# The inverse root of a norm applied behind the up-projection by VectorE, and a split made by GpSimd

### What does this kernel compute?

```python
def _rms(x, g):
    xf = x.astype(jnp.float32)
    y = xf * lax.rsqrt(jnp.mean(xf * xf, axis=-1, keepdims=True) + EPS)
    return (y * g.astype(jnp.float32)).astype(x.dtype)

def _conv_ffn(h, prev, w_in, cw, cb, w_out):
    S = h.shape[1]
    up = jnp.concatenate([prev.astype(h.dtype), h @ w_in], axis=1)
    c = cb + up[:, 0:S] * cw[0]
    for j in range(1, CONV_W):
        c = c + up[:, j:j + S] * cw[j]
    a, b = jnp.split(c, 2, axis=-1)
    return (jax.nn.silu(a) * b) @ w_out, up[:, S:]
...
    return x + y, new          # y = _conv_ffn(_rms(x, w["norm2_g"]), ...)
```

### What was edited?

ScalarE now makes the rounded part of h from x and the gain alone, and VectorE its rest, without the inverse root. The root and the inverse are made beside the first matmuls, and the inverse is multiplied in when the result of the up-projection is copied from PSUM to `up`; this copy goes from ScalarE to VectorE (`take_up`), while ScalarE still copies the two state columns. The subtraction of the gated product's split goes from VectorE to GpSimd, behind the save of the convolution's state.

```diff
             def _(pool):
-                norm.pool_low(pool)
-                def save(i):
+                def save(i, par):
                     for q in range(4):
...
                         pool.tensor_copy(conv_st[:, :, :, bass.ds(c, 1)], src.unsqueeze(3)).then_inc(S.st_saved, 1)
+                        if q % 2:
+                            pool.wait_ge(S.act_hi, 2 * i + q // 2 + 1)
+                            pool.tensor_tensor(act_lo[:, par, q // 2, :], prod[:, :], act_hi[:, par, q // 2, :].bitcast(F32),
+                                               ALU.subtract).then_inc(S.act_lo, 1)
...
             def _(pe):
-                norm.mean(pe)
+                mean(0)
+                mean(1)
                 pe.wait_ge(S.lo_done, 2)
                 for k in range(KC):
-                    norm.wait_low(pe, k)
+                    pe.wait_ge(S.norm_lo, k + 1)
+                    if k == 2:
+                        pe.wait_ge(S.norm_root, 1)
+                        mean(2)
...
             def _(act):
                 def chunk(i, j):
-                    act.wait_ge(S.up_done, 4 * i + j + 1)
                     if not (kind(i) == "first" and j < 2):
                         act.wait_ge(S.conv_done, 4 * i + j - 1)
-                        act.wait_ge(S.st_saved, 4 * i + j - 1)
-                    act.copy(up[:, b, 2:2 + 2 * BAND].rearrange("p (t c) -> p t c", c=BAND), ps[:, s0:s0 + 2, 0:BAND])
-                    act.copy(up[:, b, 2 + 2 * BAND:2 + SEQ], ps[:, s0 + 2, 0:SEQ - 2 * BAND])
...
-                norm.roots(act)
+                def high_x(k):
+                    act.mul(h_hi[:, k, :], x_t[:, k, :], cols[:, 0, gain0 + k:gain0 + k + 1]).then_inc(S.norm_hi, 1)
+                high_x(0)
                 split(0, 0)
                 split(0, 1)
-                for k in range(KC):
-                    norm.high(act, k)
+                high_x(1)
+                root(0)
+                root(1)
+                for k in range(2, KC):
+                    high_x(k)
+                root(2)
...
             def _(dve):
+                def take_up(i, j):
+                    b = j % 2
+                    s0 = 3 * b
+                    dve.wait_ge(S.up_done, 4 * i + j + 1)
+                    if not (kind(i) == "first" and j < 2):
+                        dve.wait_ge(S.conv_done, 4 * i + j - 1)
+                        dve.wait_ge(S.st_saved, 4 * i + j - 1)
+                    dve.tensor_tensor(up[:, b, 2:2 + 2 * BAND].rearrange("p (t c) -> p t c", c=BAND), ps[:, s0:s0 + 2, 0:BAND],
+                                      rinv[:, 0:2 * BAND].rearrange("p (t c) -> p t c", c=BAND), ALU.mult)
+                    dve.tensor_tensor(up[:, b, 2 + 2 * BAND:2 + SEQ], ps[:, s0 + 2, 0:SEQ - 2 * BAND], rinv[:, 2 * BAND:SEQ], ALU.mult)
+                    dve.tensor_tensor(up[:, b, SEQ + 4:UPC], ps[:, s0 + 2, SEQ - 2 * BAND:BAND], rinv[:, SEQ:T], ALU.mult
+                                      ).then_inc(S.up_copied, 1)
...
-                def low(i, par, j):
-                    q = j // 2
-                    dve.wait_ge(S.act_hi, 2 * i + q + 1)
-                    dve.tensor_tensor(act_lo[:, par, q, :], prod[:, :], act_hi[:, par, q, :].bitcast(F32), ALU.subtract).then_inc(S.act_lo, 1)
...
                 def body(i, par):
                     for j in range(4):
+                        take_up(i, j)
                         ahead(i, j, split)
...
-                            low(i, par, j)
...
-                norm.inverses(dve)
+                low_x(0)
                 split(0, 0)
                 split(0, 1)
-                norm.scaled(dve)
+                for k in range(1, KC):
+                    low_x(k)
+                dve.wait_ge(S.norm_root, BANDS)
+                dve.reciprocal(rinv[:, :], rinv[:, :]).then_inc(S.norm_inv, 1)
+                dve.wait_ge(S.norm_inv, 1)
```

More of the change, by code:

```diff
@@ L193, in build_program @@
         st_saved = sem("st_saved")
+        st_in = sem("st_in")
         x_ready = sem("x_ready")
@@ L1781, in ffn_block @@
         sq = up_flat[:, 0:2 * T].rearrange("p (b c) -> p b c", c=T)
+        st_t = w.take("st_t", [2 * FC * 2, 2, P])
         w = Region(R_V + 4 * T, R_W)
         prod = w.take("prod", [P, T])
-        st_t = w.take("st_t", [2 * FC * 2, 2, P])
-        norm = Norm(2 * 2 * FC + 8, (6, 7, 5), Region(R_Q, R_V))
+        rinv = w.take("rinv", [P, T])
+        gain0 = 2 * 2 * FC + 8
+        mean_banks = (6, 7, 6)
         w_sem = (S.w_loaded0, S.w_loaded1)
@@ L1865, in save @@
                         pool.tensor_copy(conv_st[:, :, :, bass.ds(c, 1)], src.unsqueeze(3)).then_inc(S.st_saved, 1)
-                save(0)
-                with pool.Fori(1, FG) as i:
-                    save(i)
+                        if q % 2:
+                            pool.wait_ge(S.act_hi, 2 * i + q // 2 + 1)
+                            pool.tensor_tensor(act_lo[:, par, q // 2, :], prod[:, :], act_hi[:, par, q // 2, :].bitcast(F32),
+                                               ALU.subtract).then_inc(S.act_lo, 1)
+                save(0, 0)
+                with pool.Fori(0, FG // 2) as pair:
+                    save(2 * pair + 1, 1)
+                    save(2 * pair + 2, 0)
             @block.tensor
@@ L1915, in body, with mean @@
                         down(i, 1 - par)
-                norm.mean(pe)
+                def mean(b):
+                    pe.matmul(ps[:, mean_banks[b], 0:BAND], mean_w[:, :], sumsq[:, b * BAND:(b + 1) * BAND],
+                              start=True, stop=True).then_inc(S.norm_mean, 1)
+                mean(0)
+                mean(1)
                 pe.wait_ge(S.lo_done, 2)
                 for k in range(KC):
-                    norm.wait_low(pe, k)
+                    pe.wait_ge(S.norm_lo, k + 1)
+                    if k == 2:
+                        pe.wait_ge(S.norm_root, 1)
+                        mean(2)
                     for j in range(2):
@@ L1975, in chunk @@
                     c = b * FC + 2 * i + j // 2
-                    act.wait_ge(S.up_done, 4 * i + j + 1)
                     if not (kind(i) == "first" and j < 2):
                         act.wait_ge(S.conv_done, 4 * i + j - 1)
-                        act.wait_ge(S.st_saved, 4 * i + j - 1)
-                    act.copy(up[:, b, 2:2 + 2 * BAND].rearrange("p (t c) -> p t c", c=BAND), ps[:, s0:s0 + 2, 0:BAND])
-                    act.copy(up[:, b, 2 + 2 * BAND:2 + SEQ], ps[:, s0 + 2, 0:SEQ - 2 * BAND])
-                    act.copy(up[:, b, SEQ + 2:SEQ + 4], cols[:, 2, 0:4 * FC].rearrange("p (r c) -> p r c", c=2 * FC)[:, :, bass.ds(c, 1)].rearrange("p r c -> p (r c)"))
-                    act.copy(up[:, b, SEQ + 4:UPC], ps[:, s0 + 2, SEQ - 2 * BAND:BAND]).then_inc(S.up_copied, 1)
+                    act.copy(up[:, b, SEQ + 2:SEQ + 4], cols[:, 2, 0:4 * FC].rearrange("p (r c) -> p r c", c=2 * FC)[:, :, bass.ds(c, 1)].rearrange("p r c -> p (r c)")
+                             ).then_inc(S.st_in, 1)
+                    act.wait_ge(S.st_in, 4 * i + j + 1)
                     act.wait_ge(S.up_copied, 4 * i + j + 1)
@@ L2012, in body, with root @@
                         ahead(i, 5, split)
-                norm.roots(act)
+                def high_x(k):
+                    act.mul(h_hi[:, k, :], x_t[:, k, :], cols[:, 0, gain0 + k:gain0 + k + 1]).then_inc(S.norm_hi, 1)
+                def root(b):
+                    act.wait_ge(S.norm_mean, b + 1)
+                    act.activation(rinv[:, b * BAND:(b + 1) * BAND], ps[:, mean_banks[b], 0:BAND], ACT.Sqrt,
+                                   bias=eps_c[:, 0:1]).then_inc(S.norm_root, 1)
+                high_x(0)
                 split(0, 0)
                 split(0, 1)
-                for k in range(KC):
-                    norm.high(act, k)
+                high_x(1)
[4 more added lines that the diff above has]
+                root(2)
                 body(0, 0)
@@ L2093, in body, with low_x @@
                         ahead(i, 5, split)
-                norm.inverses(dve)
+                def low_x(k):
+                    dve.wait_ge(S.norm_hi, k + 1)
+                    dve.scalar_tensor_tensor(h_lo[:, k, :], x_t[:, k, :], cols[:, 0, gain0 + k:gain0 + k + 1],
+                                             h_hi[:, k, :].bitcast(F32), ALU.mult, ALU.subtract).then_inc(S.norm_lo, 1)
+                low_x(0)
                 split(0, 0)
                 split(0, 1)
-                norm.scaled(dve)
+                for k in range(1, KC):
[3 more added lines that the diff above has]
+                dve.wait_ge(S.norm_inv, 1)
                 body(0, 0)
```

### What did one profiled run look like?

How to read it: one execution, slowest core, us unless ns; L and a number is a source line. 1 busy time by engine, 2 the same in 40 slices (tenths; PEclk the granted TensorE clock), 3 DMA queues, 4 the chain that set the end, 5 groups by cost and what they waited for, 6 DMA issues and landing times. The chain is left out here.

```text
span 3340.3 us, 49479 instructions
## 1 busy us (share of the span) xinstructions
PE 2934.7 (88%) x19032; PEld 2721.1 (81%) x19032; DVE 1788.4 (54%) x2837; ACT 1333.8 (40%) x2759; POOL 164.7 (5%) x238
## 2 busy tenths in 40 slices
PE   5887788788899999999968877788898999999997
PEld 3785677478799999999957756676687999999997
DVE  5467664755554444544565586566436444544444
ACT  5557653542232233222245574455413332222233
POOL 0200011000000000000002000120001000000000
PEclk8898889798899999999978998797898999999999
DMA  4110101013111111111031101200301111111111
GB/s 173 51 39 15 33 13 53 8 47 117 32 51 51 45 39 51 39 48 48 20 121 58 34 10 32 51 16 9 135 26 51 49 41 51 39 45 51 45 45 60
DMA packets 185835, 162.17 MB, mean 49 GB/s; under 512 B 17272, under 2 KB 172408, under 8 KB 185080
## 3 DMA queue, kind: packets, MB, share of 16 engines
q1 hardware_dynamic: 185592, 158.82, 15.2%
HBM read 129.92 MB, written 29.06 MB: 48 GB/s over the span
## 5 line engine op out<-in xcount | busy, mean ns | idle before, releaser
L1568 PE MATMUL ps<-h_hi,w_hi 128*128 128x352 f32 x2496 | 546.0, 327 | 50.8 <-DVE h_lo L324 22.6
L1568 PE MATMUL ps<-h_hi,w_lo 128*128 128x352 f32 x2496 | 541.3, 324 | 0.0
L1568 PE MATMUL ps<-h_lo,w_hi 128*128 128x352 f32 x2496 | 541.3, 325 | 0.0
L1568 PEld LDWEIGHTS ps<-h_hi,w_hi 128*128 128x128 f32 x2496 | 428.4, 191 | 58.3 <-issue 44.0
L1568 PEld LDWEIGHTS ps<-h_hi,w_lo 128*128 128x128 f32 x2496 | 431.6, 189 | 0.0
L1568 PEld LDWEIGHTS ps<-h_lo,w_hi 128*128 128x128 f32 x2496 | 428.1, 189 | 0.0
L725 PE MATMUL ps<-w_hi,h_hi 128*128 128x256 f32 (+1 forms) x1152 | 337.2, 293 | 69.1 <-DVE w_lo L890 65.0
L2072 DVE TENSOR_TENSOR x_t<-ps,x_t 128x1056 f32<-128x1056 f32 x176 | 221.1, 1256 | 289.5 <-PE ps L1568 288.8
L2048 DVE SCALAR_TENSOR_TENSOR cv<-up,cols,cv 128x1058 f32<-128x1058 f32 x88 | 116.1, 1319 | 478.1 <-ACT cv L1987 478.1
L726 PE MATMUL ps<-w_lo,h_hi 128*128 128x256 f32 (+1 forms) x1152 | 332.6, 289 | 0.0
L727 PE MATMUL ps<-w_hi,h_lo 128*128 128x256 f32 (+1 forms) x1152 | 330.3, 287 | 0.0
(11 more groups left out here) (200 smaller groups left out, 4413.5 us busy)
## 6 DMA issues: line engine op xcount, KB each, us to landing
stage<-in_f_win SPq DMA_DIRECT2D x88, 512.0 KB, 3.8
stage<-in_f_wout SPq DMA_DIRECT2D x44, 512.0 KB, 3.7
stage<-in_w_in SPq DMA_DIRECT2D x64, 256.0 KB, 3.9
x_spill<-x_t SPq DMA_DIRECT2D x2, 4224.0 KB, 14.1
o_in<-o_spill SPq DMA_DIRECT2D x8, 1056.0 KB, 10.1
x_t<-x_spill SPq DMA_DIRECT2D x2, 4224.0 KB
stage<-in_w_o SPq DMA_DIRECT2D x16, 512.0 KB, 5.9
x_in<-in_x_prompt SPq DMA_DIRECT2D x1, 4096.0 KB, 13.6
```

What stands on the lines that cost most here:

```text
L1568: last = pe.matmul(ps[:, s0 + b, 0:BAND], lh, rh_[:, b * BAND:(b + 1) * BAND], start=(first_k and n == 0), stop=(last_k and n == 2))
```

### How fast was the old version?

| | us |
|---|---|
| median of 3 runs | 3335.66 |
| lowest and highest run | 3333.11, 3339.05 |
| profiled execution, its time | 3342.06 |
| profiled execution, its span | 3340.3 |
| TensorE matmul busy in the span | 2934.7 (88%) |
| VectorE busy | 1788.4 (54%) |
| ScalarE busy | 1333.8 (40%) |
| GpSimd busy | 164.7 (5%) |

### What did the forecast say?

The prediction took TensorE to bound the feed-forward loop. From 3335.7 us it added 53 us of recurring idle TensorE and subtracted 10 us for earlier starts, giving 3378 us, range 3360 to 3404 us.

### What happened to the run time?

The edit cost 2.3% of the run time.

The changed kernel takes 3415.27 us (median of 4 runs, 3410.24 to 3420.3), against 3337.36 us before in the same comparison: the ratio is 1.0233, 95% interval 1.0215 to 1.0251. It is 78 us slower.

What follows compares the result with a forecast made beforehand.

Steps and rivals of the forecast that it cites:

- TensorE bounds the loop: Feed-forward loop: TensorE is busy 669.89 of 673 us, so any wait is paid in full; relieving other engines brings nothing.
- the head of each layer's feed-forward block gains 5 us net: Ahead of the loop: TensorE starts 7 us earlier, less about 1 and 1.3 us; 5 us per layer, 10 in all.
- TensorE idles 2.65 us in each of 20 passes, 53 us: Before the down-projection: VectorE's second weight split stands behind unit 3's copy; 2.65 us idle per pass, 53 us lost.
- the forecast's case for the other side: Down-projection: split is ready before unit 3 ends, so only the earlier start counts, 3326 us; chance of faster 0.06.
- GpSimd's slower subtraction costs nothing: Loop: subtraction takes 2.44 us against VectorE's 1.25, but residual adds keep over 1 us of slack; counted as nothing.
- The clock: TensorE's clock at the gaps: a fall in each was considered, but left out of the 3378 us sum.
- side case: If TensorE's clock falls in each gap, the kernel takes about 3405 us instead of 3378; no separate chance given.

### Why the prediction missed

The main cause of the measured outcome is an order on VectorE, and the forecast named it; what failed is the price that it put on it. In each of 20 passes VectorE's new copy of the last up-projection unit out of PSUM stands ahead of its split of the second down-projection weight, and this copy waits for that unit itself. So TensorE, which needs the weight right after the unit, stands idle for 2.66 to 2.69 us, and behind 18 of these 20 gaps it then runs for some 3.3 us at about half its clock. A pass takes 74.59 us on average instead of 70.35 (layer 0, from the first down-projection to the last: 979.71 to 1650.98 us after, 982.88 to 1616.04 us before, nine passes each). With nothing changed but the split put ahead of the copy at that step, a pass took 70.35 us again and the kernel 3325.05 us, 0.9961 of the kernel before (0.9945 to 0.9977), where the change took 1.0233.

Point by point:

- That TensorE bounds the loop and any wait of it is paid in full: right. The loop of layer 0 lost 23.8 us of TensorE's busy time in 673 us (669.89 to 646.09).
- That the head of each layer's feed-forward block gains 5 us net: right, 5.07 and 4.94 us, with the first up-projection 7.0 us closer to the mean matmuls and a new wait of 1.22 us ahead of the third unit.
- That TensorE idles 2.65 us in each of 20 passes, 53 us: right in mechanism and nearly in size. The idle time ahead of the down-projections grew by 53.6 us, and the copies and the split measured 1.3 and 1.22 us. What a pass loses by the wait is a little more, 2.9 us, or 58 us in all: with the wait filled by useless matmuls, which keeps the gap and not the low clock, a pass took 73.26 us instead of 70.35.
- That with the split ready in time only the earlier start would count, 3326 us, the forecast's case for the other side: this is what the kernel with the split put first did, 3325.05 us.
- That GpSimd's slower subtraction costs nothing: right. Given back to VectorE, with the rest of the change kept, it left the kernel at 3413.43 us, and the residual add took 1256 ns with or without it.
- The clock: this step failed. The forecast put "If the clock falls in each gap, it becomes about 3405 us" beside the sum as a side case, and put it at nothing in the likeliest time of 3378 us, without a reason. It fell behind 18 of the 20 gaps. The 27 us of the side case, for which no working is given, was the right size: 1.33 us a pass on average, 27 us in all. With the wait filled by three useless matmuls the clock stayed at 1.00 over the loop and the kernel took 3383.44 us, 31.8 us less than the change: that is about the forecast's own 3378 us, a kernel that has the gaps and not the low clock.

The sum with what was measured: 58 us of wait and 27 us of clock lost in 20 passes, 10 us gained at the two heads, 75 us in all; 78 us were measured, with an interval of 72 to 84.

The kernel before could have told this price. At the end of each layer's loop it has one gap of nearly this length; this is the one of layer 0, which the prediction does not use:

```profile
1642.04 0.78 PE L1568 MATMUL ps<-act_hi,w_hi 128*128 128x352 f32 x3 [2.53 <-issue]
1642.62 1.08 PE L1568 MATMUL ps<-act_lo,w_hi 128*128 128x352 f32 x3
1643.50 1.08 PE L1568 MATMUL ps<-act_hi,w_lo 128*128 128x352 f32 x3
1644.38 1.08 PE L1568 MATMUL ps<-act_hi,w_hi 128*128 128x352 f32 x3
```

Behind 2.53 us of idle time the groups of three take 0.88 us from start to start instead of 0.48, as they do after the change. Not every gap has this price: in the changed kernel an idle time of 1.22 us ahead of the third unit of a layer's first pass left the groups at 0.48 us, and so did two of the 20 gaps of 2.66 to 2.69 us.

### What carries over to other kernels?

When an operation that waits for a unit is put into an in-order engine's program, look at what stands behind it there: if the bounding engine needs that next, the new wait and the work are both exposed, in every pass, even where the engine is idle half of the time. Price a new gap of TensorE from a gap of similar length in the trace at hand, with the slow matmuls behind it, and put that price into the sum; here they added half as much again to the idle time (27 us to 53.6). The remedy is often the order and no less work: the same instructions with one split issued first made the change 14 us faster than the kernel before, instead of 78 us slower.

### What did the runs show of the hardware that was not expected?

- More matmuls in a loop body can cost more than their own time. With 14 more matmuls in each pass, all in a wait, pauses of 1.70 to 1.97 us came inside the first unit at each turn of the loop, beside the 0.76 to 1.36 us that stood ahead of it; with 3 longer ones (6 records) in each pass only the latter were there (0.73 to 1.25 us). The Trainium skill, page "Runtime: NRT & Kernel Launch", section "Instruction fetch mechanics", says that a taken branch breaks the sequential prefetch of instructions; the pauses at the loop's turn agree with that, but no run here separates instruction fetch from other causes.
- A copy of 4 columns by GpSimd, the save of the convolution's state, took 1.02 us while VectorE was at its weight split (at 1052.89 us after the change), and ended 0.05 us behind the split; it took 0.19 us where VectorE's split had moved away (at 1048.66 us with the split first). This holds throughout: after the change all copies took 1.00 us or more, each beside a split, and with the split first the quarter that had no VectorE work beside them took 0.19 us. The other way round nothing was seen: VectorE's residual add at 1067.41 us, beside GpSimd's subtraction from 1066.10 us on, took its usual 1.26 us.
